# The split weights of a two-block network begin 64 bytes later in each partition

**Profile.** One profiled execution on the slowest core, in us unless ns is written; L12 is line 12 of the kernel. 1 busy time (PEld: TensorE's weight loads), 2 busy tenths in 40 slices (PEclk: granted clock), 3 DMA queues, 4 the chain that ended last, 5 costly groups with the idle time before them and its releaser, 6 DMA issues.

```text
span 1967.7 us, 34517 instructions
## 1 busy us (share of the span) xinstructions
PE 1938.9 (99%) x15122; PEld 1865.1 (95%) x15122; DVE 1163.3 (59%) x1372; ACT 963.1 (49%) x1211; POOL 0.2 (0%) x4
## 2 busy tenths in 40 slices
PE   8999999999999999999999999999999999999997
PEld 8999999998999999999999999999988889998886
DVE  6777766765866656555555554675544445554454
ACT  6777655653445433434444444465444444544442
POOL 0000000000000000000000000000000000000000
PEclk9999999999999999999999999999999999999999
DMA  7566565666555666665565555466655566665563
GB/s 264 173 192 194 170 210 160 201 186 183 164 159 151 192 188 188 184 191 184 182 193 184 189 184 188 146 202 187 190 192 189 194 193 195 194 193 192 192 192 130
DMA packets 191606, 365.62 MB, mean 186 GB/s; under 512 B 11320, under 2 KB 17760, under 8 KB 191328
## 3 DMA queue, kind: packets, MB, share of 16 engines
q1 hardware_dynamic: 189728, 360.59, 59.8%
q10 hardware_dynamic: 1728, 2.83, 0.4%
HBM read 361.27 MB, written 2.11 MB: 185 GB/s over the span
## 4 chain that ended last, share of the span: by engine, by line
PE 92%; DVE 3%; ACT 2%; issue 1%; DMA 1%; SPq 0%; DVEq 0%; ACTq 0%
PE acc L1840 88%; PE misc L1840 4%; DVE w_lo L1251 1%; ACT w_hi L797 1%; DMA stage<-in_a_in 1%; DVE x L1409 0%; DVE hs L1378 0%; DVE xc L1344 0%; DVE tmp L1405 0%; SPq L750 0%; ACT u_hi L805 0%; PE misc L2128 0%; ACT t_buf L899 0%; ACT i_buf L885 0%; ACT r_buf L885 0%
## 5 line engine op out<-in xcount | busy, mean ns | idle before, releaser
L1251 DVE TENSOR_TENSOR w_lo<-stage,w_hi 128x1024 fp32r<-128x1024 f32 (+1 forms) x681 | 828.8, 1221 | 717.2 <-ACT w_hi L797 716.2
L797 ACT ACTIVATE w_hi<-stage 128x1024 fp32r<-128x1024 f32 (+1 forms) x681 | 715.5, 1057 | 816.1 <-PE acc L1840 785.6
L1840 PE MATMUL acc<-u_hi,w_hi 128*128 128x256 f32 x3056 | 856.7, 280 | 12.2 <-DVE w_lo L1251 6.7
L1840 PE MATMUL acc<-u_lo,w_hi 128*128 128x256 f32 x3056 | 851.7, 279 | 0.0
L1840 PE MATMUL acc<-u_hi,w_lo 128*128 128x256 f32 x3056 | 851.5, 279 | 0.0
L1840 PEld LDWEIGHTS acc<-u_hi,w_hi 128*128 128x128 f32 x3056 | 579.5, 190 | 18.5 <-issue 9.5
L1840 PEld LDWEIGHTS acc<-u_lo,w_hi 128*128 128x128 f32 x3056 | 575.0, 188 | 0.1
L1840 PEld LDWEIGHTS acc<-u_hi,w_lo 128*128 128x128 f32 x3056 | 575.0, 188 | 0.0
L1840 PE MATMUL acc<-w_hi,hid_lo 128*128 128x512 f32 x512 | 201.7, 394 | 0.0
L1840 PE MATMUL acc<-w_lo,hid_hi 128*128 128x512 f32 x512 | 200.7, 392 | 0.0
L1840 PE MATMUL acc<-w_hi,hid_hi 128*128 128x512 f32 x512 | 198.7, 388 | 0.0
(11 more groups left out here) (229 smaller groups left out, 2088.2 us busy)
## 6 DMA issues: line engine op xcount, KB each, us to landing
stage<-in_w_up SPq DMA_DIRECT2D x128, 512.0 KB, 3.8
stage<-in_w_down SPq DMA_DIRECT2D x128, 512.0 KB, 4.6
stage<-in_w_in SPq DMA_DIRECT2D x104, 512.0 KB, 3.7
stage<-in_w_gate SPq DMA_DIRECT2D x96, 512.0 KB, 3.8
stage<-in_a_in SPq DMA_DIRECT2D x63, 512.0 KB, 4.4
stage<-in_w_branch SPq DMA_DIRECT2D x48, 512.0 KB, 4.5
stage<-in_a_out SPq DMA_DIRECT2D x32, 512.0 KB, 4.4
stage<-in_ple_gate SPq DMA_DIRECT2D x32, 512.0 KB, 4.5
```

Source lines behind the costliest of these rows:

```text
L797: e.activation(w_hi[:, buf, a:b], stage[:, slot, a:b], ACT.Copy).then_inc(w_hi_made.up(n, h), 1)
L1251: e.tensor_tensor(w_lo[:, buf, a:b], stage[:, slot, a:b], as32(w_hi[:, buf, a:b]), ALU.subtract).then_inc(w_lo_made.up(n, h), 1)
L1840: return e.matmul(o_, lhs, rhs, start=start, stop=stop, skip_group_check=True)
```

**Starting point.**

| what | before |
|---|---|
| runs, median (lowest to highest) | 1968.44 us (1950.52 to 1969.35) |
| profiled execution, its own time | 1969.56 us |
| span of the profile, granted clock | 1967.7 us, 0.995 |
| TensorE matmul busy | 1938.9 us (99%), 15122 matmuls |
| VectorE busy | 1163.3 us (59%) |
| ScalarE busy | 963.1 us (49%) |
| chain that ended last, share of TensorE | 92% |

**Computes.**

```python
# first block: recurrent mixer (DEPTH = 1, kind 0)
u = _rmsnorm(h, norm_pre)
proj = u @ a_w_in                                   # 2048 x 4096
r = sigmoid(einsum('bsnc,ncd->bsnd', xblk, a_w_r) + a_b_r)   # 8 blocks of 256 x 256, also a_w_i
y = (h_scan * silu(gate)) @ a_w_out                 # 2048 x 2048
h = h + _rmsnorm(y, norm_post)
h = h + sigmoid(h @ ple_w_gate) * (p @ ple_w_proj)
# second block: three branches and an MLP
h = rmsnorm(x, g[0])
proj = h @ w_in                                     # 2048 x 6736
up = einsum('bsnc,ncd->bsnd', branches, w_branch)   # 3 x 1024 x 2048
gates = sigmoid((h @ w_gate) + b_gate)              # 2048 x 6144
mixed = sum(gates * up, axis=2) @ w_out
x = x + rmsnorm(mixed, g[1])
m = square(relu(rmsnorm(x, g[2]) @ w_up)) @ w_down  # 2048 x 8192 x 2048
x = x + rmsnorm(m, g[3])
```

**Modification.** The offset that hands out places in a partition goes forward by 64 bytes before `w_hi`, and by another 64 bytes after `w_lo`. So `w_hi` and `w_lo` begin 64 bytes past a multiple of 128 bytes, and everything behind them lies 128 bytes further on. No instruction, size, wait or order is changed.

```diff
         y = fixed("y", [P, KT, T])
         stage = fixed("stage", [P, N_STAGE, WCOLS])
+        cursor[0] += 64
         w_hi = fixed("w_hi", [P, N_SPLIT, WCOLS], F32R)
         w_lo = fixed("w_lo", [P, N_SPLIT, WCOLS], F32R)
+        cursor[0] += 64
         vec = fixed("vec", [P, VEC_COLS])
```

**Predicted.** TensorE was taken to bound the kernel where the change acts, with weight loads hidden behind the moving columns. The effect summed to 0, plus a few us of scatter, giving 1970 us with a range of 1948 to 2003 us.

**Outcome.** Run time went up by 2.6%.

The changed kernel takes 2018.39 us (median of 4 runs, 2017.75 to 2018.78), the kernel before 1968.89 us (median of 4 runs, 1950.52 to 1969.54). The ratio is 1.0265, with a 95% interval of 1.0216 to 1.0313: slower. The profiled execution took 2018.78 us. The kernel before had two times of its own, one run at 1950.52 us and three at 1968.44 to 1969.54 us; the four runs after lie within 1.1 us of each other.

A forecast was written before the change was run, and what follows sets the result against it.

The forecast's parts named there:

- what bounds the kernel: Where the change acts, TensorE never idles, a matmul every 117.6 ns; ScalarE's split is ahead, waiting 785.6 us in all.
- the weight loads stay hidden, sum 0: On TensorE, weight loads were expected to stay hidden behind the moving columns: sum 0, plus a few us of scatter.
- the small product with the activations `d`: Natural trial in the trace before: weights and activations both on a multiple of 128 bytes, a matmul every 120.0 ns.
- the product with 80-column weights: In the tail, weights begin in turn on a multiple of 128 bytes and 64 past: 116.1 ns, no visible alternation.
- placement alone does not explain the rate: Elsewhere `u`, half a line from its weights, also ran slower than the 113.6 ns of its trial.
- The other side: Equal places modulo 128 bytes always cost 120.0 ns: some 13,000 matmuls lose 2.4 ns each, 31 us; slower, chance 0.26.

**Why the prediction was wrong.**

The measured outcome is 2018.39 us against 1968.89 us, 2.65% slower by the ratio over the runs, where 1970 us, no change, was forecast with 2003 us as the upper bound. The chance given to slower by over 1% was 0.26.

**The main cause** is where the split weights lie relative to the split activations that stream past them. With the change, both begin at the same place modulo 128 bytes (here modulo 512 too), and a matmul of 256 columns starts every 120.0 ns; before, they lay 64 bytes apart, and one started every 113.3 or 117.8 ns. Two runs show that it is the relative place: with the weights left where they were and the activations moved 64 bytes, the kernel took 2019.85 us, 2.58% slower than the kernel before beside it; with both moved by 64 bytes it took 1969.18 us, a ratio of 0.9984 (0.9950 to 1.0018). The weights' own place makes no difference, and neither does the work of ScalarE and VectorE on them (for a tile, ScalarE took 1058 ns against 1057 ns and VectorE 1222 ns against 1221 ns).

**Right: what bounds the kernel.** TensorE was said to set the end, and the split of the weights by ScalarE and VectorE to be ahead of it. After the change TensorE is busy 99% of the span, and ScalarE waits 842.8 us for it instead of 785.6 us.

**Wrong: "the weight loads stay hidden, sum 0".** This is the step that failed: the forecast held that the place of the weights would not change the rate of TensorE and put the cost at nothing, and the matmuls of 256 columns lost 2.2 to 6.7 ns each, some 56 us in all. The forecast had the effect before it, in the small product with the activations `d`, which began on a multiple of 128 bytes as the weights did: 120.0 ns a step, against 113.6 ns for the next product. It set that aside for two reasons, and neither was enough.

- The first was the product with 80-column weights, whose slices begin in turn 0 and 64 bytes past a multiple of 128. Its step of 116.1 ns without alternation was taken as a sign that the place of the weights does not count. The reading was right: by start times to the nanosecond, the slices at equal places are not the slower ones (115.5 ns against 116.7 ns for the others before, 116.2 ns against 116.5 ns after). What it was taken to mean was wrong. Half of its slices lie at equal places before as after the change, so the product has one mean (116.1 ns before, 116.2 ns after) between the 113.3 and 120.0 ns of the pure cases, and it could not tell what a whole stage at equal places takes. Why its two kinds of slices do not show apart stays open.
- The second was that places 64 bytes apart also ran slower elsewhere in the trace (117.8 ns), so that "placement alone does not explain the rate". True, but it does not follow that placement costs nothing: places 64 bytes apart have two levels, 113.3 and 117.8 ns, and equal places are slower than both.

**The other side was named, and priced too low.** About 2000 us was given for the case that came, from 120.0 - 117.6 = 2.4 ns on 13,000 matmuls. The 120.0 ns was right. The 117.6 ns (117.8 ns by start times) was the mean of one stretch, in which the kernel before ran at its slower level; in the products `h @ ple_w_gate` and `w_up` it ran at 113.3 ns and lost 6.7 ns a matmul. Over all stages the lost time is some 56 us, less 3.4 us that the last product, whose weights stream, gained (226.7 ns a step instead of 228.9).

The Trainium skill says in "SBUF — State Buffer", section "Who interferes with whom", that TensorE has two independent read ports, one for the moving operand and one for the weight load, and that it never waits on anyone. By that rule the place of one operand beside the other would not have changed the time. The step of 120.0 ns against 113.3 or 117.8 ns, by nothing but the relative place of two operands, is at odds with the independence of their reads here; the runs do not show what it is that holds TensorE up. An attempt to tell the pairs of reads apart, with the low parts of weights and activations 64 bytes away from the places of the high parts, ended between the expectations (2014.77 us; 117.8 ns a step with `h`, 119.7 ns with `w_up`), so that remains open.

**What to carry to other kernels.**

Where TensorE is the bound and every matmul has new weights, look at the start places of stationary and moving operands modulo 128 bytes: in this kernel, with fp32r matmuls of 256 columns, equal places cost about 2.6% of the whole time, and a shift of 64 bytes in either operand brings it back. Measure the step from one start to the next, over a stretch without idle time, for the recorded duration of a matmul was 0.28 us in both cases. And when a trace holds a pure natural trial, as `d` was here, price the change by it, and by each stage's own step rather than by one stretch.

**What was not expected of the hardware.**

- The loss is graded. By start times the middle stretch (700 to 1100 us) ran at 120.0 ns a step with a distance between weights and activations of 0 modulo 512 bytes, at 118.7 ns with 128, and at 116.7 ns with 32; the whole kernel took 2018 to 2020, 2012 and 1991 us. The last of these was run beside a kernel before that took 1950.33 us at the median, the others beside one at 1968.89 and 1970.67 us. How the loss depends on the distance is not known: in the run with 32, one small product lay at 96 modulo 128 and took 119.9 ns a step.
- With a distance of 64 modulo 128 bytes (448 modulo 512 in these products) the step has two levels, 113.3 and 117.8 ns, which appear in turn within one trace and can hold for long: 117.8 ns from about 659 to 1239 us of the kernel before, 113.3 ns from 1660 to 1770 us, at the same granted clock. That the runs of this placement fall near 1950 or near 1970 us may have the same cause: at 113.3 instead of 117.8 ns the some 4920 matmuls of that long stretch would take about 22 us less. No trace of a run near 1950 us was taken, so this is an estimate only.
- With 512 moving columns, in the last product `w_down`, the order is another: 226.7 ns at a distance of 0 modulo 512, 228.9 ns at 64 modulo 128, 232.4 ns at 128 and 233.3 ns at 32. What helps the 256-column matmuls does not help these.
